# The sample tile's output projection as two 64-row column tiles

## The edit

The sample tile leaves the loop over tiles and gets `project_sample`. For each `q` it goes through the four depths and, at each, runs half 0 into rows 0 to 63 of bank 7 and half 1 into rows 64 to 127 of bank 5. `places`, `turn_h` and `route_tile` of the tiles before stand between the two calls, where they stood between parts of three projections. Both halves are done after the second call. VectorE reads half 1 from rows 64 to 127, and the sample gate is loaded into all 128 rows for that; VectorE's own order is the same.

```diff
-                        if t == NT - 1:
-                            used(use)
+
+                def project_sample(q):
+
+                    if q == 0:
+                        pe.wait_ge(L["wod"], 2 * NT - 3)
+                    uses = [mixer_use(l, 6 + hf, q) for hf in range(2)]
+                    for k in range(4):
+                        for hf in range(2):
+                            wv = W[:, uses[hf] % 6, :].rearrange("p (k c) -> p k c", c=512)
+                            ins = T.matmul(ps[(7, 5)[hf]][DEC * hf:DEC * hf + DEC, :], hT[:, 4 * q + k, SEQ:TOK], wv[:, k, :],
+                                           start=q == 0 and k == 0, stop=q == 1 and k == 3, skip_group_check=True)
+                            count(ins, L["wo"] if q == 1 and k == 3 else None)
+                    for use in uses:
+                        used(use)
...
-                for t in range(NT):
+                for t in range(NT - 1):
                     project_out(t, 0, (0, 1))
                     if t >= 2:
                         places(t - 2)
...
+                project_sample(0)
+                places(NT - 3)
+                turn_h(NT - 2)
+                route_tile(NT - 2)
+                project_sample(1)
                 places(NT - 2)
                 turn_h(NT - 1)
...
-                        act.dma_start(gt[0:DEC, 1, :], mrows[1, 2].broadcast_to([DEC, D])).then_inc(L["gt_ld"], 16)
+                        act.dma_start(gt[:, 1, :], mrows[1, 2].broadcast_to([P, D])).then_inc(L["gt_ld"], 16)
...
-                    V.tensor_tensor(wtmp[0:m, n % 2, :], ps[5 + n % 3][0:m, :], gt[0:m, t // 4, hf * 512:hf * 512 + 512],
+                    r = slice(0, m) if t < 4 else slice(DEC * hf, DEC * hf + DEC)
+                    V.tensor_tensor(wtmp[0:m, n % 2, :], ps[5 + n % 3][r, :], gt[r, t // 4, hf * 512:hf * 512 + 512],
                                     ALU.mult).then_inc(L["wod"], 1)
```

## The program it belongs to

```python
def trunk_layer(x, c, pos, past, ...):
    ...
    mix, new_state = hybrid_mixer(h, pos, past, ...)   # (tokens, 1024): attention 512, conv 512
    x = x + gt_a * (mix @ w_out)                       # output projection, gated residual
    h = rms_norm(x, g_norm_ffn) * (1 + sc_f) + sh_f
    x = x + gt_f * hierarchical_moe(h, ...)            # router, top 2 of 16 experts
    return x, new_state
```

## The kernel as it stood

| what | value |
|---|---|
| time, median of 3 (lowest to highest) | 1524.79 us (1524.25 to 1525.79) |
| the profiled execution | 1521.48 us, span 1519.7 us |
| PE busy | 1218.0 us (80%) |
| DVE busy | 752.3 us (50%) |
| PE ps<-W,hT L648 (output projection) | x320, 143.3 us busy |
| mean granted TensorE clock | 0.879 |

### One profiled run, no edit

The page is one execution under the profiler, slowest core; times in us unless marked ns, Lnnn a source line. Parts: engine busy times, 40 slices in busy tenths (PEclk is TensorE's granted clock), DMA queues, the critical chain, the costliest instruction groups (busy, mean ns, idle before and its releaser), DMA issues. The chain is left out here.

```text
span 1519.7 us, 14104 instructions
## 1 busy us (share of the span) xinstructions
PE 1218.0 (80%) x5211; PEld 726.5 (48%) x5211; DVE 752.3 (50%) x1541; ACT 336.3 (22%) x756; POOL 480.3 (32%) x292
## 2 busy tenths in 40 slices
PE   4699888945899878999708997896377995999980
PEld 0354525332445466777505544362245454777760
DVE  1109999787625521111151299998783353211114
ACT  2110231233431111111131003302535111111112
POOL 0005999443620120000020079995156011000002
PEclk9899999965999879999958998598758997999995
DMA  9961385340860579999581003011003016699975
GB/s 359 350 231 56 121 287 188 112 174 1 281 240 28 181 256 331 369 364 365 189 304 29 8 28 118 0 63 55 9 15 63 0 58 229 219 366 362 367 260 187
DMA packets 139300, 274.45 MB, mean 181 GB/s; under 512 B 16308, under 2 KB 98588, under 8 KB 132830
## 3 DMA queue, kind: packets, MB, share of 16 engines
q1 hardware_dynamic: 110272, 199.31, 38.2%
q10 hardware_dynamic: 22398, 50.63, 9.9%
q0 software_dynamic: 6560, 23.60, 4.3%
HBM read 237.89 MB, written 52.40 MB: 191 GB/s over the span
## 5 line engine op out<-in xcount | busy, mean ns | idle before, releaser
L409 PE MATMUL ps<-W,arena 128*128 128x256 f32 (+1 forms) x1280 | 348.4, 428 | 10.0 <-DMA W<-in_w_gate 4.6
L409 PEld LDWEIGHTS ps<-W,arena 128*128 128x128 f32 x1280 | 242.6, 193 | 85.6 <-issue 55.3
L419 PE MATMUL ps<-C,arena 128*128 128x128 f32 (+3 forms) x851 | 129.4, 301 | 113.1 <-DVE arena L1311 25.4
L409 PE MATMUL ps<-W,hT 128*128 128x512 f32 (+5 forms) x640 | 193.5, 463 | 1.6 <-DVE gt L1164 1.6
L419 PEld LDWEIGHTS ps<-C,arena 128*128 128x128 f32 (+3 forms) x851 | 107.8, 161 | 147.7 <-issue 52.6
L1238 DVE SCALAR_TENSOR_TENSOR arena<-arena,taps 128x606 f32<-128x606 f32 x180 | 158.9, 955 | 0.2
L1608 POOL TENSOR_TENSOR arena<-arena 128x512 f32<-128x512 f32 x8 | 89.6, 11202 | 208.0 <-ACT arena L898 208.0
L1666 POOL DMA_INDIRECT arena<-y_d,sid x20 | 20.2, 1009 | 404.4 <-DMA y_d<-arena 200.9
L409 PEld LDWEIGHTS ps<-W,hT 128*128 128x128 f32 (+1 forms) x640 | 103.5, 183 | 91.8 <-issue 82.4
L648 PE MATMUL ps<-W,hT 128*128 128x512 f32 (+1 forms) x320 | 143.3, 601 | 1.0 <-issue 1.0
L409 PE MATMUL ps<-hT,W 128*128 128x64 f32 (+1 forms) x512 | 140.5, 437 | 3.6 <-ACT hT L869 3.6
(11 more groups left out here) (217 smaller groups left out, 1167.5 us busy)
## 6 DMA issues: line engine op xcount, KB each, us to landing
W<-in_w_ada SPq DMA_DIRECT2D x48, 1024.0 KB, 6.5
W<-in_w_gate SPq DMA_DIRECT2D x32, 1024.0 KB, 10.6
W<-in_w_up SPq DMA_DIRECT2D x32, 1024.0 KB, 12.9
W<-in_w_down SPq DMA_DIRECT2D x32, 1024.0 KB, 7.8
arena<-x_d SPq DMA_DIRECT2D x33, 512.0 KB, 11.2
y_d<-arena ACTq DMA_DIRECT2D x33, 512.0 KB, 7.2
W<-in_w_in SPq DMA_DIRECT2D x16, 1024.0 KB, 14.6
W<-in_w_out SPq DMA_DIRECT2D x8, 1024.0 KB, 6.5
```

Of the source, the lines that this page charges most:

```text
L409: ins = T.matmul(out, l, r, start=n == 0, stop=n == len(pairs) - 1, skip_group_check=True)
L419: count(T.transpose(o, i, ident[0:m, 0:m]), done if n == len(outs_ins) - 1 else None)
```

## On the chip

Change in run time: +0.96%.

The kernel became slower: 1538.99 us median of four runs (1536.31 to 1546.82) against 1525.29 us (1524.25 to 1527.40), ratio 1.0096 with a 95% interval of 1.0057 to 1.0136. Forecast were 1528.3 us and at most 1532.5.

What follows compares the result with a forecast made beforehand. TensorE sets the order until the last sample projection, then one serial chain through VectorE to the first expert. Second gates 2 us later in all, plus 1.5 us likely for late slots; predicted 1528.3 us, range 1525.5 to 1532.5.

Steps and rivals of the forecast that it cites:

- Side by side, a call takes 3.44 us: Sample tile's projection: its 32 records, 13.8 us alone, should take 6.9 us on column tiles, 3.44 us per call.
- The shorter work does not reach the chain: End of each layer's mixer: only moving the sample tile's second gate moves the serial chain; everything before it does not count.
- VectorE's serial work: After the second call: first gate and add 1.4, slots 0.9, choice 3.45 us, then second gate, 1.0 us later per layer.
- All of it at full clock: Second layer's turn, router and second call: router 1255.5 to 1257.4, 3.44 us per call, no loss for a falling clock.
- The sum: TensorE, second layer: first call ends at 1251.2, router at 1257.4, second call near 1260.9, 4.9 us earlier than 1265.8.
- the forecast's path: TensorE, second layer: first call, places to 1252.2, tile 3's row at 1253.6, router 1255.5 to 1257.4, second call to 1260.9.
- a clock effect only as a way to end faster: Experts: a better granted clock there, if the earlier TensorE end reached the chain, would give about 1521 us; faster 0.06.
- laid waits into it: TensorE before tile 3's turn: it must wait for tile 3's row, ready at 1253.6, and nothing covers the copy behind it.
- Late weight slots: Half 0's second weight slot is freed only after the second call: 0 to 2.5 us per layer, likely 1.5 over both.
- the time of the three loads: Second layer: three 1 MB expert loads, not one, leave at about 1273, during the last scatters and row reload.

## Review

### Why the prediction had the direction and missed the size

The change runs the sample tile's two halves side by side, in two calls. The cause of the loss is the place of the second call, behind the turn and the router of tile 3 (the last prompt tile), and not the column tiles. Times in the stage are counted from VectorE's gate of tile 3's second half. With both calls moved together ahead of that work, and the tiles kept, the kernel ran 2.1 us faster than before (ratio 0.9986, 0.9973 to 0.9999) instead of 14.6 us slower; with the new order kept and the products in plain sequence it ran 21.3 us slower.

- **Side by side, a call takes 3.44 us: right.** Sixteen records took 3.65 us, as long as eight did before, and all 32 in one go 7.02 us against 13.8. The Trainium skill, "TensorEngine Tiling (Array Packing)", Theoretical Speedup, gives up to 2x for a dimension of at most 64; the trace agrees.
- **The shorter work does not reach the chain, and VectorE's serial work moves the sample tile's second gate 1.0 us later per layer: right at full clock.** Between its two gates VectorE now does the slots of tile 2 and the choice of tile 3, 5.87 us from gate to gate where the forecast had 5.75 (its terms add up to 1266.65, not to the 1266.8 it wrote). With TensorE's two waits filled by products that nobody reads, the second gate came 1.4 us later than before, 0.3 us of which the filling itself added (the turn began 6.2 us after tile 3's gate, not 5.9). That leaves 1.1 us, or 2.2 us in all. Putting slots and choice ahead of the first gate brought the second gate back to 18.0 us, where it was before the change.
- **All of it at full clock: this step failed.** The sum had the second call end 4.9 us earlier than the last sample product before; by the first gate, which follows it at once, it ended 1.6 and 0.3 us earlier. In the second layer TensorE's clock fell to 1.2 GHz at the turn, after small rank products and a wait of 1.31 us, and stayed there for 10.3 us: turn 1.97, router 3.60 and second call 5.63 us instead of 1.04, 1.96 and 3.65 with the waits filled. The second call ended at 17.7 us instead of 13.5 (16.4 in the first layer, where the clock fell at the router). At full clock the forecast's path holds: 13.5 less the 0.3 that the filling added is 13.2, against its 13.1. In the two layers the second gate was 4.28 and 5.59 us late; less 1.1 each this is 3.2 and 4.5, or 7.7 us, the largest term, and the forecast had none of it. The term is not independent of VectorE's serial work: with the choice ahead of the first gate the clock fell too, and the second gate still stood at 18.0 us. The forecast named a clock effect only as a way to end faster. The row that bore on it was there: in the old order the stretch held 18.00 us of TensorE work in 18.00 us, and the forecast itself laid waits into it.
- **Late weight slots, 0 to 2.5 us per layer and 1.5 us in all: right mechanism, mis-sized term.** It measured 3.1 us per layer, 6.2 in all. The kernel before with only the slots given back late took 6.56 us instead of 3.49 for the last scatter and was 7.8 us slower. The bytes would have given the size. Three loads of 1024 KB, four scatters (two of 512 and two of 256 KB) and 768 KB of gate rows leave between 1293.5 and 1302.7 us, some 5.5 MB, and the trace has the DMA engines at 343 GB/s, 5.45 MB, from 1293.5 to the landing of the last scatter at 1309.4:

```profile
1293.50:1309.40 15.90, 6.37 (x45) 5.89 (x43) 3.96 (x27) 0.74 (x2) 3.71 (x4) 0.50 0.95 343
```

In the kernel before, one load stood in the place of three, and the stretch from its issue to the scatter's landing took 12.7 us at 270 GB/s. The forecast had the time of the three loads right, 6.2 us behind the second gate. They leave there because the slots are freed by a signal on the sample tile's turn, 11.7 us behind the end of the second call (1293.05 against 1281.37); no run here frees them earlier. The Trainium skill, "DMA: Bandwidth & Descriptors", Queues, rings and completion order, says that each engine takes turns between the queues that have work; a scatter from GpSimd's queue that shares its time with SyncE's loads, 6.66 against 3.49 us, agrees with that.

Together 2.2 + 7.7 + 6.2 is 16.1 us, and 0.4 us lie in the first expert; the traces differ by 16.5 us in the stage and the times by 14.6. The size of the clock's term rests on the traces: with the waits filled the kernel was still 11.6 us slower than before by its times, 3.0 us better than the change, where the stages differ by 6.8. The range ended at +7.2 us because one term was missing and another was held to less than half.

Two things stay open. What exactly brings the clock down was not isolated: it fell as well in the kernel without column tiles, where only a wait of 0.73 us stood before the second call, and the products that filled the waits took away the idle time and added large products at once. And the kernel with both calls together is 4.4 us shorter in its stage but only 2.1 us in its time.

### What to carry to other kernels

When work on one engine gets shorter, follow the consumer's order and not the producer's end: two results that used to come one after the other and now come together put everything the consumer did in between onto the chain. A buffer given back late costs where its refill lands, so add up the bytes that are in flight when the last critical transfer goes out, and look for the instruction that carries the signal: it may stand far behind the last use. And before an interleaving is taken apart, look at what the large products were covering: in the order before they hid the waits, and the clock stayed at 1.00.

### What the runs showed of the hardware that was not expected

TensorE's granted clock fell in the middle of a stretch in which it was busy most of the time. In the second layer, after a 3.65 us run of side-by-side products at 1.00 there came 1.1 us of small products, a wait of 1.31 us, and 0.50 for 10.3 us (TensorE busy for 9.51 of them). With 1.7 us of unread products in that wait and 0.9 us in the next it was 1.00 throughout, and the 13.6 us from the first call to the end of the second had 13.58 us of work.

The clock differed between executions in code that all kernels share, ahead of the changed part: 0.80 or 0.81 in four of the seven profiled executions and 0.93 in three over the first 100 us, and between the kernel before and the change the last modulation product started 6.3 us apart. A single profile of such a kernel should be read by the stage, not by its whole span.
